# Expert rows summed into x1 in DRAM by chained scatters, in place of a second buffer

**Trace summary.** How to read it: one execution, slowest core, us unless ns; L and a number is a source line. 1 busy time by engine, 2 the same in 40 slices (tenths; PEclk the granted TensorE clock), 3 DMA queues, 4 the chain that set the end, 5 groups by cost and what they waited for, 6 DMA issues and landing times. The chain is left out here.

```text
span 1283.2 us, 18157 instructions
## 1 busy us (share of the span) xinstructions
PE 1193.8 (93%) x6596; PEld 904.2 (70%) x6596; DVE 902.4 (70%) x845; ACT 740.5 (58%) x761; POOL 301.7 (24%) x273
## 2 busy tenths in 40 slices
PE   3999999999999999899459999999999999999975
PEld 3777777777788887688336777777777777777742
DVE  3366656565476486445649989989989989899825
ACT  5365555465443426212328788777787777877613
POOL 1000000000211020100432444455444454344300
PEclk8999999999999998899769999999999999999988
DMA  5210101000311020734169999999999999999847
GB/s 180 67 34 17 34 18 34 17 18 1 71 39 29 1 99 33 297 99 131 39 249 396 393 384 385 381 388 384 385 380 378 389 381 387 379 384 384 311 180 313
DMA packets 83152, 271.63 MB, mean 212 GB/s; under 512 B 14640, under 2 KB 45472, under 8 KB 58528
## 3 DMA queue, kind: packets, MB, share of 16 engines
q1 hardware_dynamic: 72640, 248.31, 51.9%
q0 software_dynamic: 9312, 18.45, 4.4%
q10 hardware_dynamic: 1152, 4.19, 0.8%
HBM read 253.91 MB, written 25.79 MB: 218 GB/s over the span
## 5 line engine op out<-in xcount | busy, mean ns | idle before, releaser
L2107 PE MATMUL ps<-w_high,in_hi 128*96 128x512 f32 x512 | 204.2, 399 | 4.8 <-DVE hid L2035 2.9
L2107 PE MATMUL ps<-w_high,in_lo 128*96 128x512 f32 x512 | 202.3, 395 | 0.0
L2107 PE MATMUL ps<-w_lower,in_hi 128*96 128x512 f32 x512 | 202.1, 395 | 0.0
L2049 DVE TENSOR_TENSOR d_lo<-cat,d_hi 128x2048 fp32r<-128x2048 f32 x64 | 146.3, 2287 | 24.5 <-ACT d_hi L1971 23.9
L1380 POOL DMA_INDIRECT x_g<-h_dram,who x33 | 151.5, 4590 | 40.4 <-POOL who L1376 27.7
L2021 DVE TENSOR_TENSOR w_lower<-w_raw,w_high 128x2048 fp32r<-128x2048 f32 x62 | 141.7, 2285 | 23.7 <-ACT w_high L1950 23.7
L2026 DVE TENSOR_TENSOR w_lower<-w_raw,w_high 128x2048 fp32r<-128x2048 f32 x64 | 143.7, 2281 | 3.9 <-PEq L1461 3.7
L1956 ACT ACTIVATE w_high<-w_raw 128x2048 fp32r<-128x2048 f32 x62 | 118.9, 1920 | 27.9 <-PE ps L2107 14.5
L1971 ACT ACTIVATE d_hi<-cat 128x2048 fp32r<-128x2048 f32 x64 | 122.5, 1916 | 19.3 <-PEq L1461 16.5
L1950 ACT ACTIVATE w_high<-w_raw 128x2048 fp32r<-128x2048 f32 x62 | 118.2, 1907 | 0.0
L512 DVE TENSOR_TENSOR_SCAN prod<-cat 128x256 f32<-128x256 f32 (+7 forms) x64 | 83.3, 1344 | 41.7 <-ACT cat L440 41.6
(11 more groups left out here) (315 smaller groups left out, 2383.9 us busy)
## 6 DMA issues: line engine op xcount, KB each, us to landing
w_raw<-exp_w_gate SPq DMA_DIRECT2D x64, 1024.0 KB, 10.7
w_raw<-exp_w_up SPq DMA_DIRECT2D x64, 1024.0 KB
cat<-exp_w_down SPq DMA_DIRECT2D x64, 1024.0 KB, 11.1
w_raw<-w_in SPq DMA_DIRECT2D x22, 512.0 KB, 3.8
xt<-x SPq DMA_DIRECT2D x8, 512.0 KB, 7.4
w_raw<-w_out SPq DMA_DIRECT2D x8, 512.0 KB, 5.2
x_g<-x SPq DMA_DIRECT2D x8, 512.0 KB, 3.8
x_dram<-cat SPq DMA_DIRECT2D x8, 512.0 KB
```

Of the source, the lines that this page charges most:

```text
L2049: dve.tensor_tensor(d_lo[:, part], w_d[j][:, part], d_hi[:, part].bitcast(F32), ALU.subtract).then_inc(dlo, 1)
L2107: mm = pe.matmul(out, x_[:, n // 3, :], w_[:, n // 3, :], start=(n == 0), stop=(n == 3 * KD - 1))
```

**Starting point.**

| | before |
|---|---|
| time, median of 3 | 1280.29 us (1280.04 to 1282.3) |
| profiled execution's own time | 1284.75 us |
| its span | 1283.2 us |
| TensorE busy | 1193.8 us, 93% |
| VectorE busy | 902.4 us, 70% |
| ScalarE busy | 740.5 us, 58% |
| GpSimd busy | 301.7 us, 24% |
| HBM read, written | 253.91 MB, 25.79 MB |

**Reference program.**

```python
def hierarchical_moe(h, ...):
    ...
    slot_tok = jnp.full((n_slots,), T, jnp.int32).at[dest].set(tok_flat[order])
    slot_gate = jnp.zeros((n_slots,), jnp.float32).at[dest].set(gate_flat[order])
    ...
    def expert_block(args):
        e, x_blk = args
        hidden = jax.nn.silu(x_blk @ exp_w_gate[e]) * (x_blk @ exp_w_up[e])
        return hidden @ exp_w_down[e]

    yb = lax.map(expert_block, (block_expert, xb))
    y = yb.reshape(n_slots, D) * slot_gate[:, None].astype(yb.dtype)
    out = jnp.zeros((T + 1, D), y.dtype).at[slot_tok].add(y)[:T]
    return out.reshape(B, S, D)

def reference(x, ln1_g, w_in, ..., ln_f_g):
    for l in range(DEPTH):
        h = rmsnorm(x, ln1_g[l])
        x = x + hybrid_mixer(h, w_in[l], ..., w_out[l])
        h = rmsnorm(x, ln2_g[l])
        x = x + hierarchical_moe(h, w_group[l], ..., exp_w_down[l])
    return rmsnorm(x, ln_f_g)
```

**Patch.** The buffer y2 is gone. Each block's scatter adds its rows to x1 in DRAM (`compute_op=ALU.add`), so both choices of a token now name the same row, the token's. A scatter waits until the scatter of the block before it has landed. SyncE waits for the last scatter and then loads x1, eight tiles of 512 KB, and `combine` takes squares and scales these tiles; its sums are gone, and its stores are issued by SyncE in place of ScalarE. In routing, VectorE scales the last tile of h2 before it waits for that tile's logits instead of after the choice, and splits the first expert's gate weights after the block table instead of before.

```diff
     ps = ctx.enter_context(nc.psum_tensor("ps", [P, 8, HALF], F32))
 
     h2_dram = dram("h2_dram", [T, D])
-    y2_dram = dram("y2_dram", [2 * T, D])
     x1_dram = dram("x1_dram", [T, D])
     slots = nc.dram_tensor("slots", [SLOT_ROWS, 4], F32)
 
...
@@ -1506,7 +1505,7 @@
             G.step(pool.memset(rows[:], 0.0))
             for c_ in range(2):
                 for n in range(2):
-                    ins = pool.iota(rows[:, :, c_, n], [[P, NT]], base=T * c_ * n, channel_multiplier=1, **iota)
+                    ins = pool.iota(rows[:, :, c_, n], [[P, NT]], base=0, channel_multiplier=1, **iota)
...
@@ -1699,15 +1698,11 @@
                     choose(0)
             take_turned(NT - 1)
             invert(NT - 1)
+            normalize(NT - 1)
             score(NT - 1)
             dve.wait_ge(logit_done, NT)
             choose(1)
-            normalize(NT - 1)
-
-            for m in range(2):
-                dve.wait_ge(ghi, m + 1)
-                part = slice(4 * m, 4 * m + 4)
-                dve.tensor_tensor(g_lo[:, part], w_g[:, part], g_hi[:, part].bitcast(F32), ALU.subtract).then_inc(glo, 1)
+
...
             V.mark(dve.tensor_copy(block_e[:, EXPERTS:MB], ps[:, 5, 0:MB - EXPERTS]))
             V.mark(ts(block_row[:, EXPERTS:MB], ps[:, 5, P:P + MB - EXPERTS], float(STRIDE), None, ALU.add))
             V.join()
+            for m in range(2):
+                dve.wait_ge(ghi, m + 1)
+                part = slice(4 * m, 4 * m + 4)
+                dve.tensor_tensor(g_lo[:, part], w_g[:, part], g_hi[:, part].bitcast(F32), ALU.subtract).then_inc(glo, 1)
...
-    x1_in = [sem(f"c_x1_in{j}") for j in range(2)]
+    x1_in = [sem(f"c_x1_in{t}") for t in range(NT)]
+    sp_passed = sem("e_sp_passed")
...
-            for j in range(2):
-                sp.wait_ge(dlo, 4 * n_less + 2 * j + 2)
-                sp.dma_start(cat[:, KF * j:KF * (j + 1), :],
-                             k["x1_dram"][j * T // 2:(j + 1) * T // 2, :].rearrange("(t p) n -> p t n", p=P))\
-                  .then_inc(x1_in[j], 16)
             sp.dma_start(gf[:], k["a"]["ln_f_g"].rearrange("(o n) -> o n", o=1).partition_broadcast(P)
                          .rearrange("p o n -> p (o n)")).then_inc(gf_in, 16)
+            sp.wait_ge(dlo, 4 * n_less + 4)
+            sp.sem_inc(sp_passed, 1)
+            sp.wait_ge(scattered[1], 16 * n_less + 32)
+            sp.sem_inc(sp_passed, 1)
+            for t in range(NT):
+                sp.dma_start(cat[:, t, :], k["x1_dram"][t * P:(t + 1) * P, :]).then_inc(x1_in[t], 16)
...
             def scatter(j):
-                pool.indirect_dma_start(k["y2_dram"][:, :], bass.IndirectOffsetOnAxis(ap=where[j][0:CAP, 0:1], axis=0),
-                                        y[j][0:CAP, :], None, bounds_check=2 * T - 1,
-                                        oob_is_err=False).then_inc(scattered[j], 16)
+                pool.indirect_dma_start(k["x1_dram"][:, :], bass.IndirectOffsetOnAxis(ap=where[j][0:CAP, 0:1], axis=0),
+                                        y[j][0:CAP, :], None, bounds_check=T - 1,
+                                        oob_is_err=False, compute_op=ALU.add).then_inc(scattered[j], 16)
...
                     pool.wait_ge(where_made, 2 * b + 2)
                     pool.wait_ge(y_done, b + 3)
                     pool.sem_inc(passed, 1)
+                    pool.wait_ge(scattered[1 - j], 16 * i + 16 + 16 * j)
+                    pool.sem_inc(passed, 1)
                     scatter(j)
                     at = pool.value_load(block_row[0:1, bass.ds(b + EXPERTS, 1)], min_val=0, max_val=STRIDE)
...
             for j in range(2):
                 pool.wait_ge(where_made, 2 * b + 4)
                 pool.wait_ge(y_done, b + j + 3)
+                pool.sem_inc(passed, 1)
+                pool.wait_ge(scattered[1 - j], 16 * n_less + 16 + 16 * j)
                 pool.sem_inc(passed, 1)
                 scatter(j)
...
-def combine(k, c, cat, ya, x1_in, gf, gf_in):
-
-    nc, sb, sem, ps, a, ident = (k[n] for n in ("nc", "sb", "sem", "ps", "a", "ident"))
-    yb = sb("c_yb", [P, NT, D], F32, c)
-    x1 = cat
+def combine(k, c, x, out, x_in, gf, gf_in):
+
+    nc, sb, sem, a = (k[n] for n in ("nc", "sb", "sem", "a"))
     sq = sb("c_sq", [P, D], F32, c)
     ss, rms, inv = (sb(n, [P, NT], F32, c) for n in ("c_ss", "c_rms", "c_inv"))
-    loads = [sem(f"c_loads{t}") for t in range(NT)]
-    sum1, added, summed, ssd, rmsd, invd, od, stored = (
-        sem(f"c_{n}") for n in ("sum1", "added", "summed", "ss", "rms", "inv", "out", "stored"))
-
-    def on_pe(t):
-        return t % 2 == 1
-
-    def total(t):
-        return ps[:, t - 1:t + 1, :].rearrange("p b n -> p (b n)") if on_pe(t) else x1[:, t]
-
-    def wait_total(eng, t):
-        if on_pe(t):
-            eng.wait_ge(summed, t // 2 + 1)
-        else:
-            eng.wait_ge(added, t // 2 + 1)
-
-    def store(eng, t):
-        eng.wait_ge(od, t + 1)
-        eng.dma_start(a["out"][0, t * P:(t + 1) * P, :], ya[:, t]).then_inc(stored, 16)
+    ssd, rmsd, invd, od, stored = (sem(f"c_{n}") for n in ("ss", "rms", "inv", "out", "stored"))
 
     with nc.Block(no_gpsimd_drain=True) as block:
         @block.sync
         def _(sp):
             for t in range(NT):
-                rows = slice(t * P, (t + 1) * P)
-                sp.dma_start(ya[:, t], k["y2_dram"][rows, :]).then_inc(loads[t], 16)
-                sp.dma_start(yb[:, t], k["y2_dram"][T + t * P:T + (t + 1) * P, :]).then_inc(loads[t], 16)
+                sp.wait_ge(od, t + 1)
+                sp.dma_start(a["out"][0, t * P:(t + 1) * P, :], out[:, t]).then_inc(stored, 16)
             sp.wait_ge(stored, 16 * NT)
-
-        @block.tensor
...
         @block.vector
         def _(dve):
-            def sums(t):
-                dve.wait_ge(loads[t], 32)
-                dve.tensor_tensor(ya[:, t], ya[:, t], yb[:, t], ALU.add).then_inc(sum1, 1)
-                dve.wait_ge(sum1, t // 2 + 1)
-                dve.wait_ge(x1_in[t // 4], 16)
-                dve.tensor_tensor(x1[:, t], x1[:, t], ya[:, t], ALU.add).then_inc(added, 1)
-
-            def final(t):
+            dve.wait_ge(gf_in, 16)
+            for t in range(NT):
                 dve.wait_ge(rmsd, t + 1)
                 dve.reciprocal(inv[:, t:t + 1], rms[:, t:t + 1]).then_inc(invd, 1)
                 dve.wait_ge(invd, t + 1)
-                wait_total(dve, t)
-                dve.scalar_tensor_tensor(ya[:, t], total(t), inv[:, t:t + 1], gf[:], ALU.mult, ALU.mult).then_inc(od, 1)
-
-            dve.wait_ge(gf_in, 16)
-            sums(0)
-            final(0)
-            for t in range(2, NT, 2):
-                sums(t)
-                final(t - 1)
-                final(t)
-            final(NT - 1)
+                dve.wait_ge(x_in[t], 16)
+                dve.scalar_tensor_tensor(out[:, t], x[:, t], inv[:, t:t + 1], gf[:], ALU.mult, ALU.mult).then_inc(od, 1)
 
         @block.scalar
         def _(act):
             for t in range(NT):
-                wait_total(act, t)
+                act.wait_ge(x_in[t], 16)
                 if t >= 1:
                     act.wait_ge(ssd, t)
-                act.activation(sq[:], total(t), ACT.Square, accum_out=ss[:, t:t + 1]).then_inc(ssd, 1)
+                act.activation(sq[:], x[:, t], ACT.Square, accum_out=ss[:, t:t + 1]).then_inc(ssd, 1)
                 act.wait_ge(ssd, t + 1)
                 act.activation(rms[:, t:t + 1], ss[:, t:t + 1], ACT.Sqrt, bias=k["eps_t"][:], scale=1.0 / D).then_inc(rmsd, 1)
-                if t >= 2:
-                    store(act, t - 2)
-            for t in range(NT - 2, NT):
-                store(act, t)
 
```

More of the change, by code:

```diff
@@ L139, in _build @@
     k = dict(nc=nc, sb=sb, sem=sem, ps=ps, a=a, ident=ident, ones=ones, eps_t=eps_t, V=V, G=G, A=A,
-             h2_dram=h2_dram, y2_dram=y2_dram, x1_dram=x1_dram, slots=slots)
+             h2_dram=h2_dram, x1_dram=x1_dram, slots=slots)
     with nc.Block() as block:
```

**Estimate beforehand.** It took memory traffic to bound the tail and saw full DMA engines in the expert loop, with TensorE not waiting for weights. Sum: 1280.3 - 14.5 (tail) - 2.7 (routing) + 2 (loop) = 1265 us, range 1259 to 1282.

**After the run.** Change in run time: +0.81%.

| | before | after |
|---|---|---|
| time, median of 4 | 1280.99 us | 1290.99 us (1289.21 to 1292.99) |
| ratio, with its 95% interval | 1 | 1.0081 (1.0067 to 1.0096) |
| profiled execution's own time, span | 1284.75 us, 1283.2 us | 1289.21 us, 1287.6 us |
| TensorE busy | 1193.8 us | 1170.4 us |
| HBM read | 253.91 MB | 245.52 MB |

The account below looks back on a forecast made before the run.

Parts of the forecast that it names:

- the tail: After the last scatter: eight x1 loads replace sixteen y2 loads, adds go, 1.5 us allowed for the scatter; 14.5 us gained.
- routing: Before the expert loop: GpSimd's last slot scatters avoid VectorE's long operations, so the lists come out about 2.7 us sooner.
- the expert loop: Blocks between scatters: DMA engines full, but TensorE shows no wait for weights, so only 2 us lost.
- The estimate beside it: Expert loop: about 0.26 MB read back per block, 0.7 us of DMA time at 385 GB/s without slack.
- The slower side: Expert loop: summing scatter holds full DMA engines 1.4 us more per block, 43 us over 31, about 1306 us; slower 0.13.
- The chained wait: Expert loop: a scatter lands in 7.9 us, far under the 17.6 us between scatters, so waiting should be free.

**Why the prediction was wrong.**

It said 1265 us, faster; the kernel took 1290.99 us, slower. The sum had three terms: 14.5 us gained in the tail, 2.7 us gained in routing, and 2 us lost in the expert loop. The first two came out near their sizes; the third was 25 us.

**The main cause.** Each block's summing scatter adds DMA time to a loop whose DMA engines were already full, so the mean interval between the scatters of successive blocks grew from 17.62 to 18.44 us: 0.82 us over 31 intervals is 25.4 us. With the sum alone taken out of the scatter, the interval was 17.62 us again and the kernel took 1261.14 us, 30 us less than the changed kernel and 20 less than before. With the sums in and a sixth of the weight loads left out it took 1261.53 us at 17.62 us per block. So the sum is the cause, and full DMA engines are how it acts.

Nearly all of the 25.4 us fell in 24 intervals in the middle of the loop, which grew from 17.70 to 18.74 us. The queues' shares of these stretches, times the interval, give the packets' time in each block:

| kernel | interval | q1, weights | q0, gathers and scatters | sum |
|---|---|---|---|---|
| before | 17.70 us | 92.5%, 16.37 us | 8.7%, 1.54 us | 17.91 us |
| after | 18.74 us | 88.5%, 16.59 us | 11.5%, 2.16 us | 18.74 us |
| sum taken out | 17.70 us | 92.4%, 16.35 us | 8.5%, 1.50 us | 17.86 us |
| sums, a sixth of the weights left out | 17.70 us | 83.0%, 14.69 us | 12.5%, 2.21 us | 16.90 us |

With the sums q0 takes 0.62 us more than before, and the weights, for the same loads, 0.2 us more. The last 0.2 us of the 1.04 is overlap that was lost: the packets' times add up to 101% of the interval before and to 100% after. Why the weights' packets take longer and the overlap goes was not tried. The Trainium skill, in "DMA: Bandwidth & Descriptors", section "Issuing engines are not separate DMA queues", says that transfers run on the same 16 engines whichever engine started them; this trace agrees, as with q0's sums a load of down weights that SyncE issued landed after 15.1 us at the median in place of 11.3. "Collectives: The Full Stack" of the Trainium skill, section "Stop ④ — SDMA + CCE: where bytes move and the add happens", calls the add in the DMA path free, with two reads and a write; no run here separates the add from its read, and the two together cost 0.62 us of packet time per block.

**The step that failed.** "TensorE shows no wait for weights, so I count only 2 us lost in the loop." The estimate beside it, 0.7 us of DMA time per block, was near for the scatter's own packets (0.62 measured). What was wrong is that slack would take it up. An engine without a wait is no evidence of slack in what feeds it: TensorE and the DMA engines were both at 100%. Two signs stood in the trace. The DMA share of the steady stretch was 1.01. And ScalarE, two steps ahead of TensorE, already waited 13.1 us, 22 times in 400 us, for the up weights. With a sixth of the weight loads left out that wait is gone, and the share is 0.95. Without slack the prediction's own number gives 0.7 x 31 = 22 us, and the sum would have come out at about 1285, no gain.

**The slower side** was named, with the right mechanism: a summing scatter holds the full DMA engines for 1.4 us more per block, TensorE waits for weights in 31 blocks, 43 us in all. It was 0.82 us and 25.4. It was held to be unlikely because of the same misread wait.

**The tail** was predicted at 14.5 us and measured at 14.1: from the last scatter to the end 44.0 us before and 29.9 after. Sixteen loads had become eight, and the adds were gone. The terms were less exact than the total: VectorE's scaling paced the tiles at 1.4 us where ScalarE at 1.6 had been named, and the summing scatter, for which 1.5 us had been allowed, cost 2.0 (with plain scatters the stretch was 27.9 us).

**Routing** was predicted at 2.7 us, because three of GpSimd's last four slot scatters would no longer meet VectorE's long operations. The new order alone, on the kernel before, took 1277.89 against 1281.49 us, 3.6 us less. In the changed kernel's trace these scatters did fall from 1.8 to 1.9 us to 0.97. The Trainium skill's "SBUF — State Buffer", section "Summary: rules for kernel authors", says that one of VectorE and GpSimd blocks when VectorE has two SBUF inputs and GpSimd reads SBUF; the trace agrees with it in these scatters. But in the trace of the new order alone the last scatter met the moved weight split and took 2.79 us, so the last four took 5.70 us there in place of 6.59, a gain of 0.9 and not 2.7. Missed was that the weight loads queued behind the last h2 store also moved out of the way: from the end of GpSimd's last slot scatter to the load of the lists it was 3.33 us before, and 1.15 us with the new order in both traces. That the total came near 2.7 us is thus in part luck. In the traces of before and after the lead at the first block's scatter was 6.9 us, and some 3 us of that are gaps in VectorE's choice in the one profile of before, whose origin is open.

**The chained wait**, of each scatter for the one before it, was predicted to be free, and was: with the chain kept and plain writes the interval was 17.62 us.

**What to carry to other kernels.**

Where a loop streams weights, read the DMA engines' share of the steady stretch before adding traffic, and treat a share of 1 as no slack at all, even if the computing engine never waits; price the extra packets at their full time times the number of blocks, and take that for the least (0.62 us of packets cost 1.04 us of interval here). Summing in the DMA moves work from a short tail (14 us once) into every block (0.82 us, 31 times): here it cost the loop nothing only where the DMA engines had time left, as in the run with fewer weight bytes. And look for changes that come in one diff with opposite signs: here the order of routing alone was worth 3.6 us and the sums took it back.

**What the runs showed of the hardware.**

- The bytes that a summing scatter reads back are not in the counted HBM reads: they fell from 253.91 to 245.52 MB, by just the 8.39 MB of y2's sixteen loads, and are 245.52 MB with the sum taken out as well. q0's bytes leave them out too, 18.45 MB in all with the sums and without. A fall in the loop's GB/s (384 to 362) at a DMA share of 1.00 is no sure sign of them: with plain scatters and a plain read beside each it fell to 356.
- GpSimd needs longer to issue a summing scatter: 2.10 us at the median against 1.16, and 1.07 with the sum alone taken out. Part of that goes with the full DMA engines: with the sums in and a sixth of the weight loads left out it was 1.59 us.
- An indirect read of 64 rows (0.26 MB) per block into SBUF, beside a plain scatter, cost more than the sum, 1.95 us per block against 0.82, and over half of what its packets added appeared as longer weight loads on the other queue. Its cause was not tried.
